# TensorE signals the end of its first norm phase two tiles earlier

### What does this kernel compute?

```python
def rms(x):
    xf = x.astype(jnp.float32)
    return (xf * lax.rsqrt(jnp.mean(xf * xf, axis=-1, keepdims=True) + EPS)).astype(x.dtype)

def modulate(x, shift, scale):
    return rms(x) * (1 + scale[:, None]) + shift[:, None]

def token_mixing_inputs(h, p, pos):
    z = h @ p['w_in']
...
    h = modulate(x, sh1, sc1)
    hc = modulate(cx, csh1, csc1)
    na, mla, sg, gqa = token_mixing_inputs(h, p, pos)
```

### What does the change do?

In layer 0 TensorE's two phase ends are issued inside `first_norm`, in step 1 of the piecewise loop, behind `shift_columns(7)`, and no longer behind the loop. They come once more in their old place in layer 1. The number of phase ends and all other instructions and waits are as before.

```diff
@@ first_norm of TensorE
                             shift_columns(j)
                     if step == 1:
                         shift_columns(7)
+                        end(pe, "pe")
+                        end(pe, "pe")
                 base.advance(**first_norm_counts())
@@ the loop over layers of TensorE
                 p0, w = PHASES * l, width(l)
                 if l == 0:
                     first_norm()
-                end(pe, "pe")
-                end(pe, "pe")
+                else:
+                    end(pe, "pe")
+                    end(pe, "pe")
                 in_stage(l, p0 + PH_IN)
                 attention(l)
```

### What does the profiler show before the change?

How to read it: one execution, slowest core, us unless ns; L and a number is a source line. 1 busy time by engine, 2 the same in 40 slices (tenths; PEclk the granted TensorE clock), 3 DMA queues, 4 the chain that set the end, 5 groups by cost and what they waited for, 6 DMA issues and landing times.

```text
span 2355.2 us, 35196 instructions
## 1 busy us (share of the span) xinstructions
PE 2257.1 (96%) x12956; PEld 1882.6 (80%) x12956; DVE 1344.7 (57%) x1959; ACT 937.7 (40%) x1387; POOL 152.9 (6%) x163
## 2 busy tenths in 40 slices
PE   6999988999999999999999989999999999999999
PEld 4788666888888878888888876776788877888887
DVE  7455576566667465435524565646755566645545
ACT  4454656422323243213313345546643334423332
POOL 0113010000000000000000002210100000000000
PEclk8999999999999999999999999999999999999999
DMA  7122010344444211212111231111045552333233
GB/s 286 45 63 72 28 40 20 107 152 131 140 140 128 105 63 63 63 63 63 63 63 63 63 118 63 63 63 58 10 153 178 177 179 72 98 98 95 93 98 116
DMA packets 58626, 221.26 MB, mean 94 GB/s; under 512 B 6721, under 2 KB 6721, under 8 KB 57873
## 3 DMA queue, kind: packets, MB, share of 16 engines
q1 hardware_dynamic: 44496, 160.46, 20.9%
q0 software_dynamic: 14016, 59.26, 7.5%
HBM read 214.45 MB, written 5.24 MB: 93 GB/s over the span
## 4 chain that ended last, share of the span: by engine, by line
PE 85%; DVE 6%; ACT 3%; issue 3%; DMA 2%; PEld 0%; SPq 0%; DVEq 0%; ACTq 0%; PEldq 0%
PE PS L624 83%; PE PS L949 2%; DVE TM L1521 1%; ACT W_hi L1125 1%; DVE F_lo L1518 1%; ACT XY L1125 1%; DMA W_st<-w_all 1%; DVE SM L1767 1%; DVE XY L1521 1%; DVE W_lo L1518 1%; DVE H_lo L1521 1%; ACT TM L1125 1%; PEld PS L624 0%; DMA XY<-x_in 0%; ACT F_hi L1125 0%
## 5 line engine op out<-in xcount | busy, mean ns | idle before, releaser
L624 PE MATMUL PS<-H_hi,W_hi 128*128 128x512 f32 (+1 forms) x2256 | 808.0, 358 | 28.4 <-DVE H_lo L1521 10.4
L624 PE MATMUL PS<-H_lo,W_hi 128*128 128x512 f32 (+1 forms) x2256 | 795.1, 352 | 0.0
L624 PE MATMUL PS<-H_hi,W_lo 128*128 128x512 f32 (+1 forms) x2256 | 793.5, 352 | 0.0
L1518 DVE TENSOR_TENSOR W_lo<-W_st,W_hi 128x1024 fp32r<-128x1024 f32 x278 | 344.1, 1238 | 572.6 <-ACT W_hi L1125 571.3
L1125 ACT ACTIVATE W_hi<-W_st 128x1024 fp32r<-128x1024 f32 x278 | 293.7, 1057 | 824.0 <-PE PS L624 819.2
L624 PEld LDWEIGHTS PS<-H_hi,W_hi 128*128 128x128 f32 x2256 | 428.0, 190 | 102.1 <-issue 32.4
L624 PEld LDWEIGHTS PS<-H_lo,W_hi 128*128 128x128 f32 x2256 | 428.5, 190 | 59.8 <-issue 3.1
L624 PEld LDWEIGHTS PS<-H_hi,W_lo 128*128 128x128 f32 x2256 | 427.7, 190 | 58.6
L624 PE MATMUL PS<-F_hi,W_hi 128*128 128x512 f32 (+1 forms) x968 | 343.2, 355 | 14.9 <-DVE XY L1521 6.7
L624 PE MATMUL PS<-F_lo,W_hi 128*128 128x512 f32 (+1 forms) x968 | 340.4, 352 | 0.0
L624 PE MATMUL PS<-F_hi,W_lo 128*128 128x512 f32 (+1 forms) x968 | 339.2, 350 | 0.0
(11 more groups left out here) (133 smaller groups left out, 2004.5 us busy)
## 6 DMA issues: line engine op xcount, KB each, us to landing
W_st<-w_all SPq DMA_DIRECT2D x278, 512.0 KB, 3.5
RA<-w_mod POOLq DMA_DIRECT2D x40, 512.0 KB, 3.7
TM<-w_mod POOLq DMA_DIRECT2D x40, 512.0 KB, 3.7
FA<-w_ada SPq DMA_DIRECT2D x8, 512.0 KB, 17.1
XY<-bias_na POOLq DMA_DIRECT2D x2, 1792.0 KB, 8.0
XY<-x_in SPq DMA_DIRECT2D x4, 768.0 KB, 12.1
x_spill<-XY POOLq DMA_DIRECT2D x1, 3072.0 KB, 10.4
XY<-x_in POOLq DMA_DIRECT2D x1, 2688.0 KB, 10.8
```

Of the source, the lines that this page charges most:

```text
L624: return nc.tensor.matmul(o, lhsT, rhs, start=start, stop=stop)
L1518: return nc.vector.tensor_tensor(o, a, b, f)
```

### How fast was the old version?

| | |
|---|---|
| median of 3 runs | 2355.71 us (2355.28 to 2356.12) |
| the profiled execution's own time | 2356.9 us |
| its span | 2355.2 us |
| mean granted clock of TensorE | 0.993 |
| TensorE busy, matmul | 2257.1 us (96%) |
| VectorE busy | 1344.7 us (57%) |
| ScalarE busy | 937.7 us (40%) |
| GpSimd busy | 152.9 us (6%) |
| chain that ended last, by engine | PE 85%, DVE 6%, ACT 3%, issue 3%, DMA 2% |

### What happened to the run time?

The kernel needs nearly the same time, 0.18% less.

| | before | after |
|---|---|---|
| median, 20 runs each | 2357.57 us (2354.09 to 2360.66) | 2352.43 us (2350.03 to 2355.47) |
| ratio, 95% interval | | 0.9982 (0.9977 to 0.9988) |
| profiled execution, its span | 2355.2 us | 2352.8 us |

The change makes the kernel faster by 0.18%, some 4.2 us, and the interval runs from 2.8 to 5.4 us (0.0012 and 0.0023 of 2357.57). The bound of 0.2% lies inside it, with the central value on the near side. The two medians by themselves lie 5.1 us or 0.22% apart, on the other side of it, so the runs do not tell on which side of 0.2% the change is. With more runs the kernel before also has a higher median than its first three runs gave, 2357.57 and not 2355.71 us.

The account below looks back on a forecast made before the run. TensorE, idle 4.33 us ahead of the third tile behind ScalarE's late release, was taken to bound the kernel; 3.16 + 1.62 + about 0.05 = 4.8 us off 2355.7 gave 2350.9 us, range 2350.3 to 2352.6.

Parts of the forecast that it names:

- The bound of 0.2%: Whole kernel: 0.2% faster means 2351.0 us; chances 0.52 for faster than that, 0.46 for the same, 0.02 for slower.
- The first term: Hand-over from first norm to input projection: early release moves the chain up 3.16 us, TensorE's idle from 4.33 to about 1.2.
- The 0.05 us that were added for the drains: Hand-over: about 0.05 us gained because the drains no longer stand between tile and release.
- The second term: Third tile's first three pieces: with only 1.2 us of idle the clock stays up, giving 1.62 us.
- The sum: Hand-over: 3.16 us for the chain, 1.62 for the clock and about 0.05 for the drains give 4.8 us.
- hold-up of the norm by the early drains: First norm: early drains holding up its tiles would make the kernel slower; no sign seen, chance of slower 0.02.
- both terms reach the end: Behind the hand-over: everything hangs on TensorE, weights' loads included, so 4.8 us should reach the end, giving 2350.9 us.
- that end of the range: Whole kernel: clock falls even behind the short gap, or a later wait takes back 1.6 us; 3.2 us stay, 2352.5 us.

### Why was the prediction right about the mechanism and on the wrong side of its bound?

**The main cause.** TensorE stood idle ahead of the third tile of the input projection because ScalarE might not begin the next phase until TensorE had declared its norm phase ended behind two tiles, though ScalarE needed the first alone. With the phase declared behind the last shift, ScalarE starts 0.12 us behind the first tile, and TensorE's wait falls from 4.33 to 1.11 us. With the release alone moved and both drains left between the tiles the wait was also 1.11 us and the kernel took 2352.73 us, against 2352.43 us for the change and 2356.7 to 2357.6 us for the kernel before: the release is the cause and the drains are not.

**The first term, 3.16 us for the earlier chain: right.** Between the first tile's last matmul and the third tile's first there were 7.77 us before and 4.54 us after, 3.23 us less. ScalarE's and VectorE's own part, 4.14 us from the copy to the third tile, is the same in both: 3.0 us of it now lie beside the second tile, and none of it is shortened. The 0.05 us that were added for the drains had no row behind them. ScalarE started 0.19 us behind the recorded end of the tile's last matmul through the drains and starts 0.12 us behind it now, so that term is 0.07 us.

**The second term, 1.62 us for the clock: right, with a spread.** Behind 4.33 us of idle the granted clock was 0.64 in a stretch that mixes the levels of 1.2 and 2.4 GHz, and three pieces took 4.78 us; behind 1.11 us it stayed at 1.00, the level of 2.4 GHz, and they took 3.22 us. With the release left late and the idle stretch filled by 17 extra matmuls, the clock stayed at 1.00 and the way from ScalarE's release to the end of the third tile's three pieces fell from 8.92 to 7.36 us. This isolates the clock as 1.56 us of the gain; the total of that kernel, 2355.39 us with a ratio of 0.9993 (0.9984 to 1.0001), fits it and does not show it. A second profile of the kernel before lost 4.60 - 3.22 = 1.38 us there, so this term is 1.4 to 1.6 us from execution to execution. The Trainium skill, in "TensorE: Matmul & The Clock Gate", Part 1, describes such a gate with two levels: "the default state is throttled, and activity releases the throttle". The rows agree: idle lowers it, and matmuls whose results nobody reads are enough to hold it.

**The sum, 4.8 us at the hand-over: right.** GpSimd's first rotation in the input projection moved from 92.18 to 87.36 us, by 4.82 us, and its load of the mask in the first layer from 323.93 to 319.11 us, by the same. Counted from the first tile's last matmul, which takes out the differences ahead of the change, the rotation comes after 32.61 and 32.43 us in two profiles of the kernel before, after 27.84 us in both of the changed kernel, after 27.86 us with the release alone moved, and after 31.06 us with the idle stretch filled. The local gain is 4.6 to 4.8 us. No hold-up of the norm by the early drains was seen: behind them TensorE waits 0.70 us for VectorE before and after.

**The step that failed: that both terms reach the end as one exact number, from a base of 2355.71 us, and so on the far side of a bound 0.1 us away.** I gave the best odds, 0.52, to more than 0.2% (0.46 to within it). The measured ratio is 0.9982 (0.9977 to 0.9988), a gain of 0.18% or 4.2 us, within 0.2%. The term that was most mis-sized is the base. It was the median of three runs within 0.8 us; 20 runs spread over 6.6 us with a median of 2357.57 us, 1.86 us more. From that base the same 4.8 us give 2352.8 us, 0.3 us from the measured 2352.43 us, and the predicted 2350.9 us is 1.5 us below it. The gain at the end was also treated as fixed, and it is not: in the first pair of profiles the lead was 4.82 us up to 323 us, then 3.67, 5.14, 4.10 and at the end 2.4 us, as dips of TensorE's clock fall differently in each execution. Between two profiles of unaltered code, 2352.8 against 2350.8 us after the change and 2355.2 against 2356.4 us before, the span differs by 2.0 and 1.2 us, and some dips come and go (at 340 and 1930 us in one profile of the changed kernel, not in the other). The forecast gain of 0.20% lies inside the measured interval, so on which side of 0.2% the result came was chance. That 2352.43 us lies inside the range up to 2352.6 us is luck as well: that end of the range stood for a loss of the clock term, which did not happen, and the low base used up the room. The same page of the Trainium skill says in Part 1 that the number of slow matmuls at a start is "run-variable". The rows agree: from 42 to 46 us, in the norm, the granted clock was 0.74 in one profile of the kernel before and 0.99 in the other, and 0.73 and 0.90 in the two of the changed kernel.

**What stays open.** Whether the mean gain at the end is the whole of the local gain or somewhat less. The interval, 2.8 to 5.4 us, holds the whole local gain, and the differences of the medians are 5.1 us (20 runs each) and 4.3 us (the changed kernel unaltered in a second set, 11 runs against 29). The rival, that the changed kernel draws more of the later dips, has the first pair of profiles for it and the second against it: there the changed kernel is 4.14 us ahead at the first rotation (91.06 against 86.92), 2.76 us at the mask (322.80 against 320.04) and 5.6 us at the end. The clocks of all the runs speak against it. The first profiled execution of the changed kernel had a mean granted clock of 0.991, the lowest value among its 20 runs, and 2354.45 us, 2.0 us above their median. Over all 31 runs of the changed kernel the mean clock is 0.9928, and over the 29 of the kernel before for which it is on record 0.9922. Times the span, that is 17.0 against 18.3 us of clock missing in a run, 1.3 us less (0.1 us more to 2.6 us less at 95%). The slow stretch at the hand-over was (1 - 0.64) x 4.8 = 1.7 us of what the kernel before lacks. What is left for extra dips in the changed kernel is 0.4 us by this estimate and less than 2 us at the end of the interval: the first pair of profiles is not typical, and some tenths of a microsecond stay possible.

### What carries over to other kernels?

A phase barrier should be raised behind the last thing that its waiters need protection from, not behind the last thing its owner does: look for a stretch in which the bottleneck engine waits for helpers that were themselves released by it. Price an idle stretch of TensorE of some microseconds by more than its length, as the clock behind it can cost again (here 4.33 us of idle brought 1.4 to 1.6 us more), and keep that as a term of its own. Judge gains of 0.2% by landmarks close behind the change, counted from a point just ahead of it in the same profile, and by many runs on both sides, not by the end of one profile or a base of three runs.

### What did the runs show of the hardware that had not been expected?

The same program without any edit reached the first rotation at 92.18 and at 91.06 us, and with the change at 87.36 and at 86.92 us. Of these differences of 1.12 and 0.44 us, 0.95 and 0.44 us arise ahead of the third tile, in the norm, where TensorE's clock climbs back from 0.50 at different moments. The wait at the hand-over is 4.33 us in both profiles before, and 1.11 and 1.12 us in those after.

The later dips of the clock that come again begin in or right behind a wait of TensorE, like the one that the change removed. In six profiles (two of the kernel before, two of the changed kernel, one with the release alone moved and one with the idle stretch filled), the clock over the 5 us behind a wait was as follows. Behind the wait near 1455 us, of 3.2 us, it was 0.66 in all six. Behind the wait near 1650 us, of 3.5 to 3.9 us, it was 0.50 to 0.66 in all six. Behind the wait near 1530 us, of 2.9 us, it was 0.66 in five and 1.00 in one. Behind the wait near 1940 us, of 1.9 to 2.1 us, it was 0.66 in three and 1.00 in three. Near 1415 us, behind 1.54 us, it was 1.00 in all six. Length alone does not order them: near 1980 us a wait of 1.7 us had 0.50 to 0.68 behind it in all six. So the places of these dips belong to the program, and whether the clock falls at some of them differs between executions of the same code. Each of these waits may cost more than its length, as the one at the hand-over did; no run here removes one of them. The dips at 260, 340 and 1390 us have no wait of more than 1.5 us ahead of them, and their cause is not shown.
